# Two PSUM banks read as one span: score and index products of tiles with 640 to 1024 keys

**Profiler page.** One profiled execution on the slowest core, in us unless ns is written; L12 is line 12 of the kernel. 1 busy time (PEld: TensorE's weight loads), 2 busy tenths in 40 slices (PEclk: granted clock), 3 DMA queues, 4 the chain that ended last, 5 costly groups with the idle time before them and its releaser, 6 DMA issues.

```text
span 813.3 us, 12475 instructions
## 1 busy us (share of the span) xinstructions
PE 743.2 (91%) x4200; PEld 610.7 (75%) x4200; DVE 490.1 (60%) x1188; ACT 339.7 (42%) x771; POOL 168.1 (21%) x361
## 2 busy tenths in 40 slices
PE   5899988899999999987789999999989999999993
PEld 4677867677877877866677788888777788888882
DVE  6553787987777887879857433445755433333244
ACT  6655565746566576664654211111435111000120
POOL 1333324131222202220022222222230111100111
PEclk9998999999999999999979999999999999999997
DMA  9630312021202003041337422222666432233431
GB/s 289 227 111 24 103 35 85 24 71 35 78 23 91 10 26 79 18 131 27 93 110 211 139 72 71 84 98 84 213 215 207 160 127 83 91 107 108 129 104 39
DMA packets 38002, 81.93 MB, mean 101 GB/s; under 512 B 13825, under 2 KB 14993, under 8 KB 36673
## 3 DMA queue, kind: packets, MB, share of 16 engines
q1 hardware_dynamic: 31104, 61.91, 24.2%
q0 software_dynamic: 6416, 19.31, 7.4%
q10 hardware_dynamic: 432, 0.09, 0.1%
HBM read 59.71 MB, written 21.58 MB: 100 GB/s over the span
## 4 chain that ended last, share of the span: by engine, by line
PE 65%; DVE 14%; ACT 7%; issue 6%; DMA 6%; POOL 1%; DVEq 0%; SPq 0%; ACTq 0%; POOLq 0%
PE bank L997 45%; PE bank L1180 3%; PE bank L1017 3%; PE bank L1193 3%; DMA xT<-turned_x 2%; DVE probs L1933 2%; PE bank L1031 2%; DVE w_lo L1659 2%; DMA stage<-in_w_out 2%; PE bank L1102 2%; PE bank L1103 1%; DVE work L1765 1%; DVE idx L1746 1%; ACT w_hi L1338 1%; PE bank L1172 1%
## 5 line engine op out<-in xcount | busy, mean ns | idle before, releaser
L997 PE MATMUL bank<-w_hi,xT 128*128 128x512 f32 (+1 forms) x1040 | 334.6, 390 | 5.4 <-DVE xT L1692 2.6
L997 PEld LDWEIGHTS bank<-w_hi,xT 128*128 128x128 f32 x1040 | 193.2, 189 | 45.8 <-DMA xT<-turned_x 3.7
L997 PE MATMUL bank<-w_lo,xT 128*128 128x512 f32 (+1 forms) x520 | 199.9, 384 | 0.0
L997 PEld LDWEIGHTS bank<-w_lo,xT 128*128 128x128 f32 x520 | 98.4, 189 | 16.6
L997 PE MATMUL bank<-w_hi,mT 128*128 128x512 f32 x256 | 83.1, 397 | 1.2 <-DVE w_lo L1659 1.1
L1448 ACT ACTIVATE probs<-probs,low 128x128 f32<-128x128 f32 (+7 forms) x60 | 47.8, 801 | 40.4 <-DVE low L1933 40.4
L997 PEld LDWEIGHTS bank<-w_hi,mT 128*128 128x128 f32 x256 | 48.0, 188 | 14.2 <-DVE w_lo L1659 3.0
L1509 ACT ACTIVATE bank<-bank 128x384 f32<-128x384 f32 (+5 forms) x108 | 48.5, 476 | 21.6 <-PE bank L1103 21.1
L1180 PE MATMUL bank<-ident,probs 128*128 128x128 f32 (+1 forms) x284 | 44.5, 286 | 13.7 <-ACT probs L1448 13.4
L1343 ACT CAST mT<-bank 128x512 fp32r<-128x512 f32 x16 | 8.6, 588 | 105.0 <-PE bank L1031 105.0
L1746 DVE SCALAR_TENSOR_TENSOR idx<-bank,iw_s,idx 128x384 f32<-128x384 f32 (+5 forms) x84 | 48.3, 613 | 5.3 <-ACT bank L1509 2.8
(11 more groups left out here) (249 smaller groups left out, 1369.7 us busy)
## 6 DMA issues: line engine op xcount, KB each, us to landing
xT<-turned_x SPq DMA_DIRECT2D x34, 512.0 KB, 4.1
stage<-in_w_in SPq DMA_DIRECT2D x40, 256.0 KB, 2.8
turned_x<-xT SPq DMA_DIRECT2D x9, 1024.0 KB, 5.3
xin<-in_x_prompt SPq DMA_DIRECT2D x16, 256.0 KB, 3.9
y_row<-in_x_prompt SPq DMA_DIRECT2D x16, 256.0 KB, 5.1
stage<-in_w_out SPq DMA_DIRECT2D x16, 256.0 KB, 3.2
out<-y_row POOLq DMA_DIRECT2D x16, 256.0 KB, 2.4
early<-in_w_in SPq DMA_DIRECT2D x3, 1024.0 KB, 7.6
```

What stands on the lines that cost most here:

```text
L997: mm = pe.matmul(out, (lo if which == 2 else hi)[:, k, :], (w_lo if which == 1 else w_hi)[slot][:, k, 0:width], start=(i == 0), stop=(i == ...
```

**Starting point.**

| | before |
|---|---|
| median of 3 runs | 814.54 us (813.28 to 816.92) |
| profiled execution: own time, span | 814.83 us, 813.3 us |
| TensorE matmul (PE) busy | 743.2 us, 91% |
| weight load (PEld) busy | 610.7 us, 75% |
| VectorE (DVE) busy | 490.1 us, 60% |
| ScalarE (ACT) busy | 339.7 us, 42% |
| chain that ended last, by engine | PE 65%, DVE 14%, ACT 7%, issue 6%, DMA 6% |

**Computes.**

```python
logits = relu(einsum('bqhd,bld->bqhl', qi, ki))            # 8 indexer heads
index = einsum('bqhl,bqh->bql', logits, wi)
index = where(admissible, index, -inf)                     # keys of own and earlier chunks of 64
top_val, sel = top_k(index, 256)
s = einsum('bqkgd,bqnkd->bqkgn', qg, gather(k, sel)) * hd ** -0.5   # 8 heads
p = softmax(where(valid, s, -inf))
o = einsum('bqkgn,bqnkd->bqkgd', p, gather(v, sel))
```

**Patch.** For tiles with more than 512 and at most 1024 keys (`wide`), a head is one chunk. Its products are still made in two pieces, one ending at the end of the first bank and one beginning at the start of the next, so that both lie side by side in a pair of neighbouring banks; the pair is signalled once, after the second piece, and the relu, the weighted sum and the bias with minimum each run once over the whole span. `take` deals pairs that begin at an even bank, and a pair waits for the last users of both its banks. The wide index stages and what they share banks with use six banks instead of seven. The `iq` product of stages with the smaller pool goes to the bank of the `rq` product, and the `rq` parts move from heads 1 to 6 to heads 2 to 6 (for the ninth tile from heads 1 to 4 to heads 2 to 5). The warming products ahead of an index stage go to another bank, and the two turns of cached indexer keys stand behind one head instead of two.

```diff
--- before.py
+++ after.py
@@ -75,9 +75,26 @@
     return PAST + DEC if t == SAMPLE else P * (t + 1)
+def wide(t):
+    return BW < keys_of(t) <= 2 * BW
+def first_piece(n):
+    return -(-n // (2 * DEC)) * DEC
+def pieces_of(a, b):
+    return [(a, b)] if b - a <= BW else [(a, a + first_piece(b - a)), (a + first_piece(b - a), b)]
 def chunks_of(t):
     n = keys_of(t)
+    if wide(t):
+        return [(0, n)]
     size = -(-n // (-(-n // BW) * DEC)) * DEC
     return [(c, min(c + size, n)) for c in range(0, n, size)]
@@ -95,18 +112,22 @@
 BETWEEN_HEADS = {1: "kv", 5: "turn"}
+PRODUCTS = 3 * KD
 AHEAD_RQ = 5
 FIRST_RQ = {1: (0, 4), 2: (4, 8), 3: (8, 12), 4: (12, 16), 5: (16, 20), 6: (20, 24)}
-SAMPLE_RQ = {1: (0, 2), 2: (2, 4), 3: (4, 6), 4: (6, 8)}
+SAMPLE_RQ = {2: (0, 2), 3: (2, 4), 4: (4, 6), 5: (6, 8)}
+AHEAD_PARTS = {2: (0, 5), 3: (5, 10), 4: (10, 15), 5: (15, 20), 6: (20, PRODUCTS)}
 def ahead_parts(t):
-    return SAMPLE_RQ if t == SAMPLE else FIRST_RQ
-CACHED = {(NT - 2, 2): ("ci", 0), (NT - 2, 3): ("ci", 1), (NT - 1, 5): ("ck", 0), (NT - 1, 7): ("ck", 1)}
+    return SAMPLE_RQ if t == SAMPLE else AHEAD_PARTS
+CACHED = {(NT - 2, 2): ("ci", (0, 1)), (NT - 1, 5): ("ck", 0), (NT - 1, 7): ("ck", 1)}
 RETAINED = {(SAMPLE, 1): [("rk", 0)], (SAMPLE, 2): [("rk", 1)], (SAMPLE, 3): [("angles", 0)]}
@@ -146,7 +167,8 @@
         if t == NT - 1 and h in FIRST_RQ:
             order.append(("between", "rq0", FIRST_RQ[h]))
         if (t, h) in CACHED:
-            order.append(("between", *CACHED[t, h]))
+            name, which = CACHED[t, h]
+            order += [("between", name, n) for n in (which if name == "ci" else (which,))]
         if (t, h) in RETAINED:
             order += [("between", *item) for item in RETAINED[t, h]]
         if h % 2 and len(groups) > 1:
@@ -194,9 +216,6 @@
             order += [item[0] for item in held if not item[1]]
             held = [item for item in held if item[1]]
     return order + [item[0] for item in held]
-PRODUCTS = 3 * KD
 AHEAD = {0: PRODUCTS, 1: PRODUCTS // 2}
@@ -456,7 +475,8 @@
         state_s = sb("state_s", [P, RH, RD], at=at)
         assert at[0] <= nc.sbuf_usable_end, at[0]
-        bank = [ctx.enter_context(nc.psum_tensor(f"bank{b}", [P, BW], F32)) for b in range(NB)]
+        banks = ctx.enter_context(nc.psum_tensor("banks", [P, NB * BW], F32))
+        bank = [banks[:, b * BW:(b + 1) * BW] for b in range(NB)]
         filled = [ctx.enter_context(nc.semaphore(f"filled{b}")) for b in range(NB)]
         drained = [ctx.enter_context(nc.semaphore(f"drained{b}")) for b in range(NB)]
@@ -533,13 +553,20 @@
         R_BANK = {"q": 6, "k": 5, "v": 2, "kv": 3, "out": 4, "turn_q": 0, "turn_k": 1, "scores": 7}
         uses = [0] * NB
         use = {}
+        before = {}
+        last_user = [None] * NB
         turn = [0]
-        def take(key, b=None, among=NB - 1):
+        def take(key, b=None, among=NB - 1, pair=False):
             if b is None:
+                turn[0] += pair and turn[0] % among % 2
                 b = turn[0] % among
-                turn[0] += 1
+                turn[0] += 1 + pair
+            covers = range(b, b + 1 + pair)
             use[key] = (b, uses[b])
+            before[key] = sorted({last_user[x] for x in covers if last_user[x]})
+            for x in covers:
+                last_user[x] = (b, uses[b])
             uses[b] += 1
         def take_turned(t, among=NB - 1):
@@ -559,9 +586,10 @@
                     if step[2][1][0] == 0:
                         take(("rq", "A", step[2][0]), NB - 2)
                 elif step[0] == "between" and step[1] not in ("weights", "rk", "angles", "aq", "rq0"):
-                    take((step[1], "A", step[2]), among=among)
+                    own = step[1] == "iq" and among == NB - 2
+                    take((step[1], "A", step[2]), NB - 2 if own else None, among)
                 elif step[0] in ("score", "turn"):
-                    take((*step, t), among=among)
+                    take((*step, t), among=among, pair=step[0] == "score" and wide(t))
             take(("attended", t), NB - 1)
             if t == SAMPLE:
                 take(("back", t), R_BANK["out"])
@@ -571,28 +599,30 @@
                 take((s, "A", t))
             take_turned(t)
-        def take_x(t):
+        def take_x(t, among=NB - 1):
             for half in range(2):
-                take((f"x{half}", "A", t))
+                take((f"x{half}", "A", t), among=among)
         take_x(0)
         take_rows(0)
         for t in range(TILES):
             take(("aq", "A", t), NB - 1)
+            among = NB - 2 if wide(t) else NB - 1
             for kind, *step in index_order(t):
                 if kind == "index":
-                    take(("index", *step, t))
+                    take(("index", *step, t), among=among, pair=wide(t))
                 elif kind == "x":
-                    take_x(step[0])
+                    take_x(step[0], among)
                 elif kind == "fold":
                     take(("fold", step[1]))
             if t:
                 take_attention(t - 1)
             else:
                 take_rows(1)
-            take(("turn_aq", "A", t), among=NB - 3 if t == SAMPLE else NB - 1)
+            among = NB - 3 if t == SAMPLE else NB - 2 if wide(t) else NB - 1
+            take(("turn_aq", "A", t), among=among)
             if t:
-                take(("back", t - 1), among=NB - 3 if t == SAMPLE else NB - 1)
+                take(("back", t - 1), among=among)
         take_attention(SAMPLE)
         base_r = list(uses)
         base_o = [b + (AHEAD_RQ if i == R_BANK["q"] else TILES) for i, b in enumerate(base_r)]
@@ -612,6 +642,13 @@
         def of(key):
             return bank[bank_use(key)[0]]
+        def span(key, n):
+            if n <= BW:
+                return of(key)[:, 0:n]
+            start = (bank_use(key)[0] + 1) * BW - first_piece(n)
+            return banks[:, start:start + n]
         def wait_filled(eng, key):
             b, n = bank_use(key)
             eng.wait_ge(filled[b], n + 1)
@@ -622,6 +659,10 @@
         def wait_free(eng, key):
+            if isinstance(key[-1], int) and key in use:
+                for b, n in before[key]:
+                    eng.wait_ge(drained[b], n + 1)
+                return
             b, n = bank_use(key)
             if not (isinstance(n, int) and n == 0):
                 eng.wait_ge(drained[b], n)
@@ -1069,7 +1110,7 @@
             def index(t):
                 if 2 <= t < SAMPLE:
-                    keep_busy(("index", *index_steps(t)[0], t))
+                    keep_busy(("back", t - 2) if wide(t) else ("index", *index_steps(t)[0], t))
                 if t >= 2:
                     turn_back(t - 2)
                 wait_drained(pe, ("turn_iq", "A", t))
@@ -1098,9 +1139,11 @@
                     a, b = chunks_of(t)[c]
                     key = ("index", h, c, t)
                     wait_free(pe, key)
-                    out = of(key)[:, 0:b - a]
-                    pe.matmul(out, iqT[:, h, :], kiT_hi[:, a:b], start=True, stop=False)
-                    pe.matmul(out, iqT[:, h, :], kiT_lo[:, a:b], start=False, stop=True).then_inc(*fills(key))
+                    for i, j in pieces_of(a, b):
+                        out = span(key, b - a)[:, i - a:j - a]
+                        pe.matmul(out, iqT[:, h, :], kiT_hi[:, i:j], start=True, stop=False)
+                        mm = pe.matmul(out, iqT[:, h, :], kiT_lo[:, i:j], start=False, stop=True)
+                    mm.then_inc(*fills(key))
             def project_r(name, t, first=False, part=(0, PRODUCTS), begins="q"):
                 x = ("spill", spill_no("R", t)) if name == begins else None
@@ -1168,9 +1211,11 @@
                     if kind == "score":
                         a, b = chunks_of(t)[n]
                         wait_free(pe, key)
-                        out = of(key)[:, 0:b - a]
-                        pe.matmul(out, aqT[:, h, :], kT_hi[:, kv, a:b], start=True, stop=False)
-                        pe.matmul(out, aqT[:, h, :], kT_lo[:, kv, a:b], start=False, stop=True).then_inc(*fills(key))
+                        for i, j in pieces_of(a, b):
+                            out = span(key, b - a)[:, i - a:j - a]
+                            pe.matmul(out, aqT[:, h, :], kT_hi[:, kv, i:j], start=True, stop=False)
+                            mm = pe.matmul(out, aqT[:, h, :], kT_lo[:, kv, i:j], start=False, stop=True)
+                        mm.then_inc(*fills(key))
                     elif kind == "turn":
                         if (h, n) == (0, 0) and t in FIRST_TURN:
                             keep_busy(key, *FIRST_TURN[t])
@@ -1506,7 +1551,7 @@
                     a, b = chunks_of(t)[c]
                     key = ("index", h, c, t)
                     wait_filled(act, key)
-                    act.activation(of(key)[:, 0:b - a], of(key)[:, 0:b - a], ACT.Relu).then_inc(relued, 1)
```

(7 more changed lines are left out.)

**Outcome.** Run time went up by 0.92%.

The changed kernel is slower: 822.07 us (median of 5 runs, 821.52 to 824.6) against 814.54 us (also 5 runs), a ratio of 1.0092 with a 95% interval of 1.0071 to 1.0113, or about 7.5 us. VectorE was relieved as planned and the kernel still lost time, because TensorE stood idle longer.

The account below looks back on a forecast made before the run. The prediction took TensorE to bound the first seven stages and VectorE's bias chain the last, tile 7's attention. Gains of 2.4, 1 and 0.7 us, together 4.1, gave 810.4 us, range 804.5 to 817.

Parts of the forecast that it names:

- That TensorE's work stays and only its waits count: All eight stages: the same products are made, so a stage gains only where TensorE waits; mostly hidden in the first seven.
- The saving of a joined instruction: VectorE, per head: one joined weighted sum saves some 205 ns, one joined bias and minimum 0.4 us.
- 2.4 us gained in the attention of tile 7: Attention of tile 7: the chain runs through VectorE's bias instructions for heads 2 to 7, 6 x 0.4 = 2.4 us saved.
- 1 us gained in the attention of tile 6: Attention of tile 6: on VectorE's chain only for its last four heads, 1.6 us at most, 1 counted.
- 0.7 us gained in the other six stages: Other six stages: saving hidden behind TensorE; iq's own bank removes waits, longer index ends cost about 0.7; 0.7 us gained.
- The rival of the forecast: Eight stages, 64 heads: pairs stall TensorE about 0.3 us a head, 830 us; slower by over 0.5% given 0.18.

**Why the prediction was wrong.**

The main cause of the slowdown is that the new deal of PSUM banks put products that TensorE needs early on banks that VectorE frees late. Two changes to the deal take the 7.5 us away: with the products ahead of the index stages dealt so that the first two index heads find free pairs, the ratio to the kernel before fell from 1.0092 to 1.0035; with the keys-and-values product in the seventh bank instead, outside the deal, and the retention parts a head later, to 1.0050; with both, to 1.0006 (0.9988 to 1.0025). Part of the loss passes through TensorE's clock: the trace of the changed kernel has three stretches of over 3 us at the lower clock in the attention part, the one before and the one with both changes one each. Not each of the three follows a wait for a bank.

- **That TensorE's work stays and only its waits count: right.** TensorE is busy 743.3 us after and 743.2 before. VectorE lost 10.7 us of work, and none of that shortened the stages of tiles 3 to 6.
- **The saving of a joined instruction, 0.2 us for the weighted sum and 0.4 us for bias and minimum: right.** 206 ns and 0.40 us were measured.
- **2.4 us gained in the attention of tile 7: right.** From its first turned head to the first score of the ninth tile it took 43.95 us before (363.69 to 407.64) and 41.53 us after (374.83 to 416.36), 2.4 us less. With only the scores joined and the index products single again (811.97 us, ratio 0.9960) it took 41.96 (364.41 to 406.37), 2.0 us less.
- **1 us gained in the attention of tile 6: wrong, and in sign.** From its first score to TensorE's next turn of attention queries it took 36.48 us before and 39.65 after, 3.2 us more. The forecast looked at the last four heads, where VectorE's instructions got shorter, and not at the first ones, where the keys-and-values product stands on the bank of score head 2. Before, that bank was free in time. After, VectorE ended the index stage 2.25 us after TensorE's first score (318.10 to 320.35), 0.51 before (310.12 to 310.63); the bias of the first two heads, the guess on GpSimd and the first search step come between that and score head 2, and the product waited 2.71 us. About 1.2 us of this stood elsewhere before: the first score had waited 1.91 us, on a bank of the last index head, and now waits 0.70, on the pair of the last but one.
- **0.7 us gained in the other six stages, by iq's own bank and in spite of a longer end of each index stage: this is the step that failed most.** Measured from one turn of TensorE's attention queries to the next, the index stage of tile 4 with the attention of tile 3 lost 2.6 us, and that of tile 5 with the attention of tile 4 lost 3.3. The forecast counted the bank that iq no longer takes, which no run isolated, but treated the rest of the new deal as neutral. It is not: 4.34 us of waiting at index head 0 of tile 4 where the pool goes from seven banks to six in the middle of the deal, so that the first pair begins on the bank used last; and 2.37 us at head 1 of tile 5, because the two products ahead lie across two pairs and leave only one pair free. In tiles 6 and 7 the same two products share a pair, and the index stages start with at most 0.33 us of such a wait. The longer end of the index stages was put too low at 0.7 us, as far as the runs tell: with both changes to the deal the kernel stays at 1.0006, and with single index products it is at 0.9960, so some 0.46 points, 3.7 us (2.7 by the medians), lie between them, which differ in the joined index products and the deal around them. In tile 5 VectorE ends the joined index stage 15.73 us after TensorE's first index product with both changes, and 14.71 with single ones; how the rest divides stays open.
- **The rival of the forecast, pairs stalling TensorE by 0.3 us a head in 64 heads to 830 us: right in kind, wrong in form and size.** Most heads find their pair free: apart from the two long waits of index heads, no index or score head of these stages waits for more than 0.70 us. The three longest waits for a bank, of 4.34, 2.71 and 2.37 us, each stand at one place of one stage, and 822 us came of it. The range of 804.5 to 817 left no room for single long waits.

**What to carry to other kernels.**

When buffers are dealt in turn, a change of their number or alignment redraws who waits for whom: write down for each early taker the last user of its buffer and when that user lets go, above all where the pool's size changes and where one product follows a long choice or search. Joining two instructions saves their fixed part on the engine, but hands the first half over later; where another engine is the limit, the saving can be hidden and the delay not. An engine can be busy 10.7 us less and the kernel 7.5 us slower, so look at when a stage's last instruction ends, not at how much it works.

**What the runs showed of the hardware that was not expected.**

One VectorE or ScalarE instruction may read a span over two PSUM banks at no extra cost that the trace shows: the weighted sum took 610 ns for 384 f32 and 745 for 512, 1.05 ns a key more, and 1284 ns for 1024 over two banks is on that line (745 + 512 x 1.05 = 1283). The relu over both banks took 1014 ns, and 585 for 512 in one. The products are still made in two pieces; the Trainium skill says in "PSUM — Partial Sum Buffer" (section "The four PSUM rules") that one matmul output stays within one bank of 512 f32, which no run here tested.

A wait of TensorE can cost more than its length, and its length alone does not tell whether it does. After the 4.34 us wait the granted clock was 0.50 for the next 3.6 us, which is 1.2 of 2.4 GHz, and after the 2.71 us wait it was 0.63 on average for 4.6 us, in which the keys-and-values product took 5.41 us (329.94 to 335.35) in place of 3.80 (320.52 to 324.32). After the 2.37 us wait it stayed at 1.00. In "TensorE: Matmul & The Clock Gate" (Part 1) the Trainium skill says that the throttled state is the default and that activity releases it; the two stretches agree, and the third shows a wait of 2.37 us that did not bring the clock down. Shorter waits did: in the kernel before, 1.91 us (to 310.12) were followed by 0.62 and 0.50 for 3.4 us. A wait of 1.64 us for ScalarE stands ahead of tile 7's index stage in both kernels; the clock behind it was 1.00 in the kernel before and 0.53 for 3.3 us in the changed one, and from the turn of queries to the first index product it took 3.17 us in place of 1.77.

The mean granted clock of the runs goes with the time: 0.977 in the changed kernel (822.07 us), 0.982 in the kernel before (815.47 us), 0.985 with both changes to the deal (814.62 us) and 0.987 with single index products (811.97 us). Why the lower clock falls on one stretch and not on another is not shown.
